# A hybrid encoder layer on eight cores: the low parts of weight and token tiles made by VectorE over the raw tiles

## The chip, the cores and the metric

The kernel runs on all 8 cores of one Trainium2 chip. A core has TensorE (PE; PEld is its weight load), VectorE (DVE), ScalarE (ACT), GpSimd (POOL) and SyncE (SP), each with its own instruction stream; they wait for each other by semaphores only. Nothing passes between cores: each takes its inputs from memory and writes its own 256 of the 2048 tokens. The metric is the device time of the slowest core in microseconds. The profile is of one execution, of its slowest core (core 5).

## The reference

One layer over x (2048 tokens, 1024 channels), all in float32:

```python
h = rmsnorm(x, norm_w)
proj = einsum('bsd,de->bse', h, w_in)          # 6176 columns: u_p, z_p, q, k, v, z_d, logits
y_pool = pool_mixer(u_p, ...) * silu(z_p)      # windowed means, a map per group
qkv = silu(depthwise_conv5(q, k, v))
y_dn = deltanet(q, k, v, g, beta)              # forward and backward, chunks, 8 heads of 128
x = x + concat(y_pool, y_dn * silu(z_d)) @ w_out
return rmsnorm(x, final_norm_w)
```

In the delta rule each chunk needs the inverse of a lower triangular matrix (unit diagonal plus products of its keys with decays), and a state of 128x128 per head goes from chunk to chunk.

## The kernel before

**Who computes what.** Each core runs the scan of both directions up to its own 256 tokens, so it projects keys and values of all 2048 tokens, and the rest only of its own. The tokens stand in seven blocks of 256 (260 columns with halo) and the own block (272). The projection is cut into units: one weight tile of 1024x128 by one block. 88 weight tiles give 160 units; a key or value tile serves two or four units of the first stage and two of the second, a query tile and each tile of the third stage serve one.

**Products in three parts.** TensorE multiplies in its fast 32-bit format. So each operand is split into a high part (its rounded copy, made by ScalarE) and a low part (raw minus high), and each of a unit's 8 contraction steps is three matmuls: w_hi by x_hi, w_hi by x_lo, w_lo by x_hi (L248, 24 to a unit). A tile is loaded by SyncE into w_raw (L235), ScalarE writes w_hi (L221), GpSimd subtracts and writes w_lo (L227), TensorE waits for w_lo. The raw tile has one slot in the first stage and two later; w_hi and w_lo have two slots each, then three. A load waits until GpSimd has made the low part of the tile that was in its slot.

**The stages.** The *first stage* (to about 306 us) normalises the token blocks in rounds. In a round VectorE scales a block (L665), ScalarE makes its high part, GpSimd its low part (L540, L536 for the front half of block 0), and up to six units of earlier blocks run. Each unit is evacuated by ScalarE, convolved by VectorE with four steps of 256 columns (L268), passed through SiLU, and for a key squared and summed by TensorE (L589). The *second stage* (to about 830 us, 72 units) runs beside the scan, the *third* (to about 1050 us, 24 units) beside the scan of the core's own chunks; the *output stage* follows.

**A step of the scan.** It handles four heads of two chunks at a time in 13 numbered places. VectorE makes the triangular matrix (sc_lt, L1351); SyncE writes it to memory and loads its diagonal blocks; GpSimd inverts them row by row (L1405 to L1417, two operations of some 0.3 us for each of 14 rows); SyncE stores them and loads them back as sc_tm and sc_x_odd (L947 to L958); TensorE and VectorE join them in three levels (L1036, L1324, L1081, L1335). GpSimd also adds the mask to the decays (L1441) and in the third stage scales the queries (L1448).

**What sets the order.** Everything is written out by hand. `spread` cuts the units' matmuls over the places of the steps by the numbers of SHARE, and says at which place a unit ends (`ends`). ScalarE and GpSimd take a tile's next split at that place, GpSimd's being places 4 to 7 inside an inversion; SyncE's loads stand at the same places between its loads and stores for the scan. VectorE's convolutions stand at the next of six places, CALM. Each engine's queue is strictly in order.

## Time and profile before

| | |
|---|---|
| median of 3 runs | 1128.56 us (1123.24 to 1133.4) |
| the profiled execution | 1124.73 us; span 1122.9 us; cores 1101.7 to 1122.9 us |
| busy | PE 971.3 (86%), DVE 755.5 (67%), ACT 639.4 (57%), POOL 502.7 (45%) |
| mean granted clock of core 5 | 0.942 |
| w_hi on ScalarE, L221 | 88 of 1.064 us |
| load of a weight tile, 512 KB | 4.3 us from issue to landing |
| mask addition on GpSimd, L1441 | 36 of 1.376 us |
| scaling on VectorE, L665, 260 columns | 0.484 us in the median |

The busy time of PE overlaps between matmuls, so a PE that is 99% busy may still have a matmul every 0.12 us or every 0.22 us: the granted clock tells which. In a table by windows the first number is the length of the stretch, then the busy time of each engine in it, the granted clock, the busy share of the DMA engines and GB/s. A wait names the engine and line that stood, what released it, the sum, the number of times and the longest.

### The profile page before, as it was taken

How to read it: one execution, taken by the hardware profiler on the slowest of the kernel's cores; microseconds unless marked ns; L12 is line 12 of the kernel's file. 1: busy time of each engine (PE TensorE's matmuls, PEld its weight loads, DVE VectorE, ACT ScalarE, POOL GpSimd, SP SyncE). 2: the span in 40 equal slices, each digit the busy share in tenths (PEclk: the TensorE clock that was granted, in tenths of full speed). 3: DMA queues.
4: the chain of work that ended last, by engine and by line, in shares of the span. 5: the costliest groups of instructions: out<-in, count | busy, mean ns of one | idle time of the engine just before them, and what ended most of it. 6: DMA issues, size and time to landing. Idle time of an engine off the chain costs nothing. (4 is left out here: it accounts for less than half of the span.)

```text
span 1122.9 us, 21970 instructions; the slowest of 8 cores (1101.7 to 1122.9 us)
## 1 busy us (share of the span) xinstructions
PE 971.3 (86%) x8110; PEld 906.3 (81%) x8110; DVE 755.5 (67%) x1488; ACT 639.4 (57%) x1440; POOL 502.7 (45%) x713
## 2 busy tenths in 40 slices
PE   2799799979786998999999898988778988899887
PEld 1688688879785997988999897888778877889765
DVE  3889878789744577887777595687845453553584
ACT  4677677337454565666777576576535544434662
POOL 2344444111247543675366457445726656651010
PEclk9899989989977898999999998999979998899899
DMA  6644333222364455445653565565464465532562
GB/s 187 173 121 137 110 86 90 77 71 81 88 155 117 135 163 142 133 132 149 170 155 93 171 193 150 159 176 135 116 205 129 129 198 130 147 112 70 169 222 96
DMA packets 176138, 153.66 MB, mean 137 GB/s; under 512 B 56080, under 2 KB 143520, under 8 KB 175008
## 3 DMA queue, kind: packets, MB, share of 16 engines
q1 hardware_dynamic: 150128, 138.23, 43.3%
q10 hardware_dynamic: 25904, 14.03, 4.1%
q8 instruction: 65, 1.06, 0.4%
q14 instruction: 41, 0.34, 0.1%
HBM read 115.23 MB, written 36.99 MB: 136 GB/s over the span
## 5 line engine op out<-in xcount | busy, mean ns | idle before, releaser
L227 POOL TENSOR_TENSOR w_lo<-w_raw,w_hi 128x1024 fp32r<-128x1024 f32 x88 | 214.5, 2440 | 345.1 <-ACT w_hi L221 343.5
L268 DVE SCALAR_TENSOR_TENSOR be_acc<-own_raw,vecs_sb,be_acc 128x256 f32<-128x256 f32 x288 | 214.9, 750 | 31.4 <-ACT be_acc L256 23.6
L268 DVE SCALAR_TENSOR_TENSOR fi_acc<-fi_row,vecs_sb,fi_acc 128x256 f32<-128x256 f32 x256 | 177.8, 705 | 35.5 <-ACT fi_acc L256 28.4
L248 PE MATMUL bank<-fi_x_hi,w_hi 128*128 128x260 f32 x512 | 153.1, 299 | 3.7 <-POOL fi_x_lo L540 3.4
L248 PE MATMUL bank<-fi_x_hi,w_lo 128*128 128x260 f32 x512 | 148.7, 290 | 0.0
L248 PE MATMUL bank<-fi_x_lo,w_hi 128*128 128x260 f32 x512 | 148.6, 290 | 0.0
L248 PE MATMUL bank<-x_late_hi,w_hi 128*128 128x260 f32 x384 | 116.6, 304 | 18.9 <-POOL w_lo L227 10.5
L221 ACT ACTIVATE w_hi<-w_raw 128x1024 fp32r<-128x1024 f32 x88 | 93.7, 1064 | 53.2 <-DMA w_raw<-in_w_tiles 53.2
L248 PE MATMUL bank<-x_own_hi,w_hi 128*128 128x272 f32 (+1 forms) x384 | 115.8, 302 | 7.8 <-POOL w_lo L227 7.8
L248 PE MATMUL bank<-x_own_lo,w_hi 128*128 128x272 f32 (+1 forms) x384 | 115.6, 301 | 0.0
L248 PE MATMUL bank<-x_late_lo,w_hi 128*128 128x260 f32 x384 | 114.9, 299 | 0.0
L248 PE MATMUL bank<-x_late_hi,w_lo 128*128 128x260 f32 x384 | 114.9, 299 | 0.0
L248 PE MATMUL bank<-x_own_hi,w_lo 128*128 128x272 f32 (+1 forms) x384 | 114.7, 299 | 0.0
L248 PEld LDWEIGHTS bank<-fi_x_hi,w_hi 128*128 128x128 f32 x512 | 101.2, 198 | 4.9 <-issue 4.2
L248 PEld LDWEIGHTS bank<-fi_x_lo,w_hi 128*128 128x128 f32 x512 | 101.1, 197 | 0.2
L248 PEld LDWEIGHTS bank<-fi_x_hi,w_lo 128*128 128x128 f32 x512 | 100.7, 197 | 0.0
L248 PEld LDWEIGHTS bank<-x_late_hi,w_hi 128*128 128x128 f32 x384 | 76.6, 199 | 20.8 <-POOL w_lo L227 11.0
L1415 POOL TENSOR_TENSOR sc_t_blocks<-sc_t_blocks,sc_product 64x14 f32<-64x14 f32 (+6 forms) x252 | 77.6, 308 | 19.7
L1413 POOL TENSOR_TENSOR sc_product<-sc_l_blocks,sc_t_blocks 64x14 f32<-64x14 f32 (+6 forms) x252 | 74.2, 294 | 18.7
L248 PEld LDWEIGHTS bank<-x_own_hi,w_hi 128*128 128x128 f32 x384 | 73.9, 192 | 10.0 <-POOL w_lo L227 8.7
L1405 POOL TENSOR_SCALAR sc_t_blocks<-sc_l_blocks 64x256 f32<-64x256 f32 x18 | 20.2, 1122 | 128.5 <-DMA sc_l_blocks<-l_rows 128.5
L248 PEld LDWEIGHTS bank<-x_late_lo,w_hi 128*128 128x128 f32 x384 | 76.3, 199 | 1.1
(236 smaller groups left out, 2287.5 us busy)
## 6 DMA issues: line engine op xcount, KB each, us to landing
w_raw<-in_w_tiles SPq DMA_DIRECT2D x88, 512.0 KB, 4.3
sc_k<-kvq_rows SPq DMA_DIRECT2D x36, 256.0 KB, 4.3
sc_dmat<-gc_rows SPq DMA_DIRECT2D x36, 256.0 KB, 5.8
l_rows<-sc_lt SPq DMA_DIRECT2D x36, 256.0 KB, 5.3
sc_tm<-t_rows SPq DMA_DIRECT2D x36, 256.0 KB, 4.7
sc_v<-kvq_rows SPq DMA_DIRECT2D x36, 256.0 KB, 6.6
kvq_rows<-be_acc ACTq DMA_DIRECT2D x69, 128.0 KB, 3.4
kvq_rows<-fi_acc SPq DMA_DIRECT2D x64, 128.0 KB, 3.4
```

The costliest lines, as they stand in the source:

```text
L221: act.activation(sh.w_hi[weight_slot(t)][:, :, :], sh.w_raw[raw_slot(t)][:, :, :], ACT.Copy).then_inc(sh.w_hi_done, 1)
L227: pool.tensor_tensor(sh.w_lo[weight_slot(t)][:, :, :], sh.w_raw[raw_slot(t)][:, :, :], sh.w_hi[weight_slot(t)][:, :, :].bitcast(F32), ALU. ...
L248: last = pe.matmul(bank[:, 0:width], w[:, k, :], v[:, k, part], start=(m == 0), stop=(m == 3 * KT - 1))
L268: dve.scalar_tensor_tensor(acc, row[:, at + tap:at + tap + OWN], sh.conv(x.block, tap, CONV_TILE[x.kind] + x.h), acc, ALU.mult, ALU.add).t ...
L1405: chained(pool.tensor_scalar(t[:, :, :], l_turned[:, :, :].rearrange("q s c -> q c s"), -1.0, None, ALU.mult))
L1413: chained(pool.tensor_tensor(product, l_turned[:, s, s + 1:SUB].unsqueeze(2).broadcast_to(shape), t[:, s, 0:s].unsqueeze(1).broadcast_to(s ...
L1415: chained(pool.tensor_tensor(t[:, s + 1:SUB, 0:s], t[:, s + 1:SUB, 0:s], product, ALU.subtract))
```

## The change

- The low parts of all weight tiles are made by VectorE. In the first stage the subtraction stands ahead of the convolution of the last unit of the tile two before it; in the second behind the convolution of the last unit of the tile three before; in the third at that place too, ahead of the window sums.
- The low parts of the token blocks 1 to 6 are made by VectorE as well, behind the convolution of the unit at which GpSimd made them. GpSimd keeps the front half of block 0 and the own block.
- w_lo is written over w_raw: the two names have the same space. There are three such slots in the first stage and five later, in the space that one or two raw and two or three low slots took. w_hi keeps two and three slots.
- A load waits for the load before last (same semaphore) and for TensorE to have left the tile whose low part is in the slot, and no longer for a low part. It is issued for the tile 3 ahead in the first stage (as before), and 4 ahead later (5 before).

```diff
@@ -154,21 +154,21 @@
 RING_FIRST, RING = 2, 3
-assert N_TILES_FIRST % RING_FIRST == 0
+LOW_FIRST, LOW = 3, 5
+assert N_TILES_FIRST % RING_FIRST == 0 and N_TILES_FIRST % LOW_FIRST == 0
 
...
 
-def raw_slot(t):
-
-    ahead = N_TILES_FIRST + RING_FIRST
-    return 0 if t <= ahead else (t - ahead) % 2
-
-
-RAW_BEFORE = [[b for b in range(t) if raw_slot(b) == raw_slot(t)] for t in range(len(TILES))]
-LAST_IN_SLOT = {t: max([b for b in range(t) if weight_slot(b) == weight_slot(t)], default=None) for t in range(len(TILES))}
+def low_slot(t):
+
+    return t % LOW_FIRST if t < N_TILES_FIRST else (t - N_TILES_FIRST) % LOW
+
+
+LAST_IN_SLOT, LAST_IN_LOW = ({t: max([b for b in range(t) if slot(b) == slot(t)], default=None) for t in range(len(TILES))}
+                             for slot in (weight_slot, low_slot))
 SQUARED = [u for u in range(N_FIRST, N_BESIDE) if UNITS[u].kind in "kq"]
@@ -213,26 +213,41 @@
 
+def low_ring(nc, sh, scope, slots):
+
+    for n in slots:
+        with nc.sbuf_tensor(f"w_raw{n}", [P, KT, P], F32) as raw:
+            sh.w_raw.append(raw)
+        sh.w_lo.append(scope.enter_context(nc.sbuf_tensor(f"w_lo{n}", [P, KT, P], F32R)))
+
+
+def raw_weight(sh, t):
+
+    return sh.w_raw[low_slot(t)][:, :, :]
+
+
 def split_weight_high(act, sh, t):
 
-    act.wait_ge(sh.w_in[raw_slot(t)], (len(RAW_BEFORE[t]) + 1) * 16)
+    act.wait_ge(sh.w_in[t % 2], (t // 2 + 1) * 16)
     if LAST_IN_SLOT[t] is not None:
         act.wait_ge(sh.unit_ps, LAST_UNIT[LAST_IN_SLOT[t]] + 1)
-    act.activation(sh.w_hi[weight_slot(t)][:, :, :], sh.w_raw[raw_slot(t)][:, :, :], ACT.Copy).then_inc(sh.w_hi_done, 1)
-
-
-def split_weight_low(pool, sh, t):
-
-    pool.wait_ge(sh.w_hi_done, t + 1)
-    pool.tensor_tensor(sh.w_lo[weight_slot(t)][:, :, :], sh.w_raw[raw_slot(t)][:, :, :], sh.w_hi[weight_slot(t)][:, :, :].bitcast(F32),
-                       ALU.subtract).then_inc(sh.w_lo_done, 1)
+    act.activation(sh.w_hi[weight_slot(t)][:, :, :], raw_weight(sh, t), ACT.Copy).then_inc(sh.w_hi_done, 1)
+
+
+def split_weight_low(dve, sh, t):
+
+    dve.wait_ge(sh.w_hi_done, t + 1)
+    dve.tensor_tensor(sh.w_lo[low_slot(t)][:, :, :], raw_weight(sh, t), sh.w_hi[weight_slot(t)][:, :, :].bitcast(F32),
+                      ALU.subtract).then_inc(sh.w_lo_done, 1)
 
...
 
-    if RAW_BEFORE[t]:
-        sp.wait_ge(sh.w_lo_done, RAW_BEFORE[t][-1] + 1)
-    sp.dma_start(sh.w_raw[raw_slot(t)][:, :, :], a["w_tiles"][TILES[t], :, :, :]).then_inc(sh.w_in[raw_slot(t)], 16)
+    if t >= 2:
+        sp.wait_ge(sh.w_in[t % 2], t // 2 * 16)
+    if LAST_IN_LOW[t] is not None:
+        sp.wait_ge(sh.unit_ps, LAST_UNIT[LAST_IN_LOW[t]] + 1)
+    sp.dma_start(raw_weight(sh, t), a["w_tiles"][TILES[t], :, :, :]).then_inc(sh.w_in[t % 2], 16)
 
@@ -403,13 +418,13 @@
                         if LAST_UNIT[UNITS[u].tile] == u and u + 1 < N_FIRST:
-                            load_weight(sp, a, sh, UNITS[u].tile + RING_FIRST + 1)
+                            load_weight(sp, a, sh, UNITS[u].tile + LOW_FIRST)
                 sp.wait_ge(gct_done, 2)
...
                 store(N_FIRST - 1)
-                load_weight(sp, a, sh, N_TILES_FIRST + RING_FIRST)
+                load_weight(sp, a, sh, N_TILES_FIRST + LOW_FIRST - 1)
                 for n in range(NACC):
@@ -527,28 +542,10 @@
 
-                def low(b):
-                    if b == SB0:
-                        pool.wait_ge(cleared, 4 * 16)
-                    hi, lo = sh.x_parts(b)
-                    if b == 0:
-                        pool.wait_ge(front_hi, 1)
-                        pool.tensor_tensor(lo[:, FRONT, :], raw(0)[:, FRONT, :], hi[:, FRONT, :].bitcast(F32), ALU.subtract
-                                           ).then_inc(x_ready, 1)
-                        return
-                    pool.wait_ge(x_hi, b + 1)
-                    pool.tensor_tensor(lo, raw(b)[:, :, :], hi.bitcast(F32), ALU.subtract).then_inc(x_ready, 1)
-
-                for r, units in enumerate(rounds):
-                    if r in (0, 1):
-                        split_weight_low(pool, sh, r)
-                    if r < NBS and not units:
-                        low(r)
-                    for i, u in enumerate(units):
-                        if LAST_UNIT[UNITS[u].tile] == u:
-                            split_weight_low(pool, sh, UNITS[u].tile + 2)
-                        if r < NBS and i == lead(r):
-                            low(r)
+                hi, lo = sh.x_parts(0)
+                pool.wait_ge(front_hi, 1)
+                pool.tensor_tensor(lo[:, FRONT, :], raw(0)[:, FRONT, :], hi[:, FRONT, :].bitcast(F32), ALU.subtract
+                                   ).then_inc(x_ready, 1)
 
@@ -673,6 +670,13 @@
 
+                def low(b):
+                    if b == SB0:
+                        dve.wait_ge(cleared, 4 * 16)
+                    hi, lo = sh.x_parts(b)
+                    dve.wait_ge(x_hi, b + 1)
+                    dve.tensor_tensor(lo, raw(b)[:, :, :], hi.bitcast(F32), ALU.subtract).then_inc(x_ready, 1)
+
                 n = [0]
@@ -756,12 +760,18 @@
                         scale(r)
+                    if r in (0, 1):
+                        split_weight_low(dve, sh, r)
                     if r + 1 < NB and not units:
...
                             reduce(r + 1)
+                        if LAST_UNIT[UNITS[u].tile] == u:
+                            split_weight_low(dve, sh, UNITS[u].tile + 2)
                         convolve(dve, sh, u, row[u % NROW], acc[u % NACC][:, :])
+                        if r < NBS and i == lead(r):
+                            low(r)
                         if r == NB and i == LOGITS_AT - 1:
@@ -1544,15 +1554,15 @@
                 step_loads(sp, sh, sc, -2, lambda q: None)
-                for t in (N_TILES_FIRST + RING, N_TILES_FIRST + RING + 1):
+                for t in range(N_TILES_FIRST + LOW_FIRST, N_TILES_FIRST + LOW):
                     load_weight(sp, a, sh, t)
...
                             t = UNITS[u].tile
-                            if LAST_UNIT[t] == u and t + RING + 2 < len(TILES):
-                                load_weight(sp, a, sh, t + RING + 2)
+                            if LAST_UNIT[t] == u and t > N_TILES_FIRST and t + LOW - 1 < len(TILES):
+                                load_weight(sp, a, sh, t + LOW - 1)
 
@@ -1630,16 +1640,8 @@
                 step_pool(pool, sh, sc, -2, lambda q: None)
-                split_weight_low(pool, sh, N_TILES_FIRST + RING - 1)
                 for i, n in enumerate(STEPS_FIRST):
-                    def fill(q):
-                        for j in ends[i, q]:
-                            u = first_unit + j
-                            t = UNITS[u].tile
-                            if LAST_UNIT[t] == u and t + RING < len(TILES):
-                                split_weight_low(pool, sh, t + RING)
-
-                    step_pool(pool, sh, sc, n, fill)
+                    step_pool(pool, sh, sc, n, lambda q: None)
 
@@ -1725,10 +1727,14 @@
 
+                split_weight_low(dve, sh, N_TILES_FIRST + RING - 1)
                 for i, n in enumerate(STEPS_FIRST):
...
                             conv(j)
+                            t = UNITS[first_unit + j].tile
+                            if LAST_UNIT[t] == first_unit + j and t + RING < len(TILES):
+                                split_weight_low(dve, sh, t + RING)
                         if q == 2 and i and squared[i - 1]:
@@ -1765,8 +1771,8 @@
                             t = UNITS[first_unit + j].tile
-                            if t + RING + 2 < len(TILES):
-                                load_weight(sp, a, sh, t + RING + 2)
+                            if t + LOW - 1 < len(TILES):
+                                load_weight(sp, a, sh, t + LOW - 1)
 
@@ -1799,13 +1805,7 @@
                 for i, n in enumerate(STEPS_OWN):
-                    def fill(q):
-                        for j in ends[i, q]:
-                            t = UNITS[first_unit + j].tile
-                            if t + RING < len(TILES):
-                                split_weight_low(pool, sh, t + RING)
-
-                    step_pool(pool, sh, sc, n, fill)
+                    step_pool(pool, sh, sc, n, lambda q: None)
 
@@ -1852,6 +1852,9 @@
                         for j in convolved[i, q]:
+                            t = UNITS[first_unit + j].tile
+                            if t + RING < len(TILES):
+                                split_weight_low(dve, sh, t + RING)
                             if j in pooled:
...
```

The first place is VectorE's stream in the second round of the first stage (units 1 to 6): scaling of a block (fi_x_raw), the two sums of squares (fi_squares, fi_ss), the convolution steps (fi_acc). Before:

```order
L665 SCALAR_TENSOR_TENSOR fi_x_raw<-fi_x_raw,vecs_sb,fi_rstd 128x260 x8
L268 SCALAR_TENSOR_TENSOR fi_acc<-fi_row,vecs_sb,fi_acc 128x256 x8
L651 TENSOR_TENSOR fi_squares<-fi_squares 128x4x260
L656 TENSOR_TENSOR fi_ss<-fi_squares 128x2x260
L268 SCALAR_TENSOR_TENSOR fi_acc<-fi_row,vecs_sb,fi_acc 128x256 x16
```

and now:

```order
L662 SCALAR_TENSOR_TENSOR fi_x_raw<-fi_x_raw,vecs_sb,fi_rstd 128x260 x8
L240 TENSOR_TENSOR w_lo<-w_raw,w_hi 128x1024
L283 SCALAR_TENSOR_TENSOR fi_acc<-fi_row,vecs_sb,fi_acc 128x256 x8
L648 TENSOR_TENSOR fi_squares<-fi_squares 128x4x260
L653 TENSOR_TENSOR fi_ss<-fi_squares 128x2x260
L240 TENSOR_TENSOR w_lo<-w_raw,w_hi 128x1024
L283 SCALAR_TENSOR_TENSOR fi_acc<-fi_row,vecs_sb,fi_acc 128x256 x8
L240 TENSOR_TENSOR w_lo<-w_raw,w_hi 128x1024
L283 SCALAR_TENSOR_TENSOR fi_acc<-fi_row,vecs_sb,fi_acc 128x256 x4
L678 TENSOR_TENSOR fi_x_lo<-fi_x_raw,fi_x_hi 128x8x260
L283 SCALAR_TENSOR_TENSOR fi_acc<-fi_row,vecs_sb,fi_acc 128x256 x4
```

Three weight tiles and one token block have come in between the same scalings, sums and 24 convolution steps.

The second place is GpSimd's stream in the third stage, from the end of one inversion (L1417, now L1427) to the beginning of the next (L1405, now L1415). Before:

```order
L1417 COPY sc_x_blocks<-sc_t_blocks 32x256
L227 TENSOR_TENSOR w_lo<-w_raw,w_hi 128x1024
L1441 TENSOR_TENSOR sc_dmat<-sc_dmat,consts_sb 128x512 x2
L1448 TENSOR_TENSOR sc_qs_0<-sc_q,sc_eb 128x512
L1448 TENSOR_TENSOR sc_qs_1<-sc_q,sc_eb 128x512
L227 TENSOR_TENSOR w_lo<-w_raw,w_hi 128x1024 x3
L1405 TENSOR_SCALAR sc_t_blocks<-sc_l_blocks 64x256
```

and now:

```order
L1427 COPY sc_x_blocks<-sc_t_blocks 32x256
L1451 TENSOR_TENSOR sc_dmat<-sc_dmat,consts_sb 128x512 x2
L1458 TENSOR_TENSOR sc_qs_0<-sc_q,sc_eb 128x512
L1458 TENSOR_TENSOR sc_qs_1<-sc_q,sc_eb 128x512
L1415 TENSOR_SCALAR sc_t_blocks<-sc_l_blocks 64x256
```

The four tiles between the two inversions are gone; those within an inversion are gone too.

The third place is VectorE's stream in the same stage, from the join of the first level (sc_tm) to the last join of the step (sc_xm); ow_win and m are the window sums. Now:

```order
L1334 TENSOR_TENSOR sc_m_both<-bank,consts_sb 128x256
L1345 TENSOR_TENSOR sc_tm_0<-sc_tm_0,bank 128x8x32
L1345 TENSOR_TENSOR sc_tm_1<-sc_tm_1,bank 128x8x32
L240 TENSOR_TENSOR w_lo<-w_raw,w_hi 128x1024
L1840 TENSOR_TENSOR ow_win<-ow_row 128x271
L1840 TENSOR_TENSOR ow_win<-ow_win 128x269
L1840 TENSOR_TENSOR ow_win<-ow_win 128x265
L1840 TENSOR_TENSOR ow_win<-ow_win 128x257
L1847 TENSOR_TENSOR ow_win<-ow_win,cores_sb 128x8 x2
L1849 SCALAR_TENSOR_TENSOR m<-ow_win,ow_row 128x256
L1326 COPY sc_m_last<-bank 64x256 x2
L1345 TENSOR_TENSOR sc_xm<-sc_xm,bank 64x4x64 x2
```

Before, the row of w_lo was not there, and the rest stood in the same order.

## Rows read from the trace of the kernel before

**Rows 1.** windows by stage: columns, then busy us of each engine in the stretch.
```profile
core 5: us, PE busy (x) PEld busy (x) DVE busy (x) ACT busy (x) POOL busy (x), PEclk, DMA share, GB/s
30.00:306.00 276.00, 246.52 (x1830) 227.62 (x1828) 232.69 (x365) 170.54 (x320) 90.56 (x31) 0.95 0.36 104
306.00:830.00 524.00, 463.17 (x4179) 443.95 (x4180) 361.84 (x785) 322.43 (x813) 281.44 (x477) 0.93 0.54 149
830.00:1050.00 220.00, 194.03 (x1819) 184.32 (x1817) 101.51 (x260) 96.66 (x256) 118.53 (x193) 0.95 0.45 127
```

**Rows 2.** costliest groups (busy us, mean ns), then single lines (ns min/median/max).
```profile
L227 POOL TENSOR_TENSOR w_lo<-w_raw,w_hi 128x1024 fp32r<-128x1024 f32 x88 | 214.5, 2440 | 345.1 <-ACT w_hi L221 343.5
L268 DVE SCALAR_TENSOR_TENSOR be_acc<-own_raw,vecs_sb,be_acc 128x256 f32<-128x256 f32 x288 | 214.9, 750 | 31.4 <-ACT be_acc L256 23.6
L268 DVE SCALAR_TENSOR_TENSOR fi_acc<-fi_row,vecs_sb,fi_acc 128x256 f32<-128x256 f32 x256 | 177.8, 705 | 35.5 <-ACT fi_acc L256 28.4
...
L2054 DVE TENSOR_TENSOR ou_w_lo<-ou_raw,ou_w_hi 128x1024 fp32r<-128x1024 f32 x16 | 19.3, 1222 | 8.9 <-ACT ou_w_hi L1932 8.9
...
L268 DVE SCALAR_TENSOR_TENSOR fi_acc<-fi_row,vecs_sb,fi_acc x256: 469/485/4809, 40.3 to 306.2; 128x256 f32<-128x256 f32 x128
...
L540 POOL TENSOR_TENSOR x_late_lo<-fi_x_raw,x_late_hi x3: 4664/4680/4732, 125.3 to 185.5; 128x2080 fp32r<-128x2080 f32 x3
```

**Rows 3.** timeline (start us, us), VectorE then GpSimd.
```profile
40.33 6.37 DVE L268 SCALAR_TENSOR_TENSOR fi_acc<-fi_row,vecs_sb,fi_acc 128x256 f32<-128x256 f32 x4
...
39.94 4.92 POOL L540 TENSOR_TENSOR fi_x_lo<-fi_x_raw,fi_x_hi 128x2080 fp32r<-128x2080 f32 x1
```

**Rows 4.** windows, columns as in rows 1: two rounds of the first stage, its end.
```profile
68.00:95.00 27.00, 25.53 (x194) 22.89 (x194) 22.26 (x32) 20.21 (x37) 12.48 (x4) 1.00 0.43 127
95.00:122.00 27.00, 25.38 (x193) 22.67 (x192) 26.07 (x34) 20.17 (x37) 12.81 (x4) 1.00 0.43 128
242.00:302.00 60.00, 59.69 (x486) 59.45 (x484) 51.82 (x97) 31.69 (x71) 9.76 (x4) 0.97 0.29 81
```

**Rows 5.** waits of TensorE, whole span: us in total, times, longest.
```profile
PE bank L1036 <- DMA sc_x_odd<-x_rows: 20.8, 8, 4.1
PE bank L248 <- POOL w_lo L227: 18.7, 7, 5.5
PE bank L589 <- ACT fi_sq L475: 12.2, 6, 5.9
PE bank L1081 <- DVE sc_m_both L1324: 6.6, 6, 1.6
```

**Rows 6.** windows, columns as in rows 1: single steps of the scan.
```profile
473.00:507.00 34.00, 32.46 (x316) 30.89 (x316) 29.48 (x64) 23.67 (x61) 20.18 (x36) 1.00 0.57 162
507.00:543.00 36.00, 33.30 (x326) 31.99 (x325) 28.36 (x61) 24.58 (x63) 21.19 (x36) 1.00 0.51 132
656.00:699.00 43.00, 37.48 (x338) 35.89 (x338) 31.04 (x73) 30.92 (x79) 26.00 (x38) 0.93 0.62 180
699.00:738.00 39.00, 36.66 (x334) 35.08 (x334) 26.45 (x57) 23.46 (x58) 20.61 (x36) 0.95 0.49 142
858.00:895.00 37.00, 33.91 (x324) 32.14 (x325) 18.72 (x55) 16.24 (x41) 19.88 (x37) 1.00 0.51 146
895.00:939.00 44.00, 35.78 (x320) 34.06 (x319) 20.96 (x57) 19.55 (x52) 31.59 (x45) 0.92 0.50 144
```

**Rows 7.** waits of SyncE's queue: us in total, times, longest.
```profile
SPq L235 <- POOL w_lo L227: 427.7, 67, 17.0
```

**Rows 8.** chain of waits (start us, us, what) near 931 us.
```profile
931.19 2.35 POOL w_lo L227
933.56 0.33 SPq L235
```

**Rows 9.** timeline of GpSimd: the same operation twice in one inversion.
```profile
414.63 0.44 POOL L1413 TENSOR_TENSOR sc_product<-sc_l_blocks,sc_t_blocks 64x54 f32<-64x54 f32 x1
417.28 0.28 POOL L1413 TENSOR_TENSOR sc_product<-sc_l_blocks,sc_t_blocks 64x54 f32<-64x54 f32 x1
```

13 lines of the change are left out of this document (6 added, 7 removed).

## The prediction

> **What bounds the kernel now.** I read the windows by stage first, then TensorE's waits, then the durations behind them. TensorE is busy 246.5 of 276 us in the first stage (30 to 306 us), 463.2 of 524 in the second (306 to 830) and 194.0 of 220 in the third (830 to 1050) [rows 1]. So it sets the time, except where it stands and where its clock is at 1.2 instead of 2.4 GHz (a mean of 0.93 to 0.95). What makes it stand is listed: 18.7 us for w_lo from GpSimd, 20.8 us for the DMA of the inverted blocks (sc_x_odd), 12.2 us for the squares behind VectorE's convolution [rows 5].
>
> Behind all three lies GpSimd's low part of a weight tile: 88 of 2.44 us each, and GpSimd stands 345 us ahead of them waiting for the high part [rows 2]. In the second and third stage it stands or works there with the inversion queued behind. SyncE is held as well: its load of a tile waits 427.7 us in 67 waits for w_lo, up to 17 us [rows 7], and the stores and loads of the inverted blocks are queued behind that load. The chain of waits shows it once in full: w_lo 2.35 us at 931.19, then the weight load that waited for it, and only then the stores of the block inverted before 931 [rows 8].
>
> The third price is on VectorE. One step of the convolution takes 0.485 us in the median, the mean is 0.705 and 0.750 us, the longest 4.8 us [rows 2]. While GpSimd made the 4.92 us low part at 39.94, four steps from 40.33 took 6.37 us instead of 1.94 [rows 3]. So the two engines exclude each other there. Over the first stage that is 177.8 - 256 x 0.485 = 53.6 us, over the second 214.9 - 288 x 0.485 = 75.2 us; the second sum holds stops by GpSimd's mask additions too, which stay.
>
> **The change part by part.**
>
> *VectorE gets the low parts.* The same 128x1024 subtraction is in the trace on VectorE at 1.22 us (L2054) [rows 2]: 88 x 1.22 = 107 us. The six token blocks are 2080 wide, no such row on VectorE: 2080/1024 x 1.22 = 2.48 us each, 15 us; above by GpSimd's own 4.68 us (28 us), below by 1.22 (7 us). I take 2.5 by the nearest row. Added: 122 us. Taken off: between 53.6 (first stage only) and 128.8 us of stops; I take 110, since about three quarters of the second sum should be w_lo's by GpSimd's time (40 x 2.44 = 98 us there, against about 36 mask additions of half that). VectorE's work grows by about 12 us in 1123: its load stays, only its place changes.
>
> *First stage.* A round of six units takes 27 us, with VectorE busy 22.3 and 26.1 us, TensorE 25.5 and 25.4 at full clock [rows 4]. Without its stops VectorE's round is six convolutions of 4 x 0.485 (11.6), eight scalings of about 0.49 (3.9) and two sums (about 2), together 17.6; three tiles (3.7) and a block (2.5) make it 23.8. Before it was a mean of 24.2. The gain is small there: what goes is single stops of 2 to 4.8 us that reached TensorE through the squares (12.2 us, [rows 5]) and the slow clock after them. New is that w_lo stands ahead of the convolution of a tile's last unit and waits for ScalarE's 1.06 us high part, that low(b) waits for the block's high part, and that the first w_lo stands ahead of the second block's sums: +1.2 us at the start. At the end of the stage (242 to 302) TensorE is at 59.7 of 60 with VectorE at 51.8: nothing to win. I take 12 of squares and slow clock, less 1: **-11 us**, between 0 and -20.
>
> *Second stage.* Of the twelve steps from 315 to 774 us six run at PEclk 1.00 and take 34 to 36 us, mean 35.5; the six others 39 to 43, mean 41.0 (the ends of both groups) [rows 6]. The work is the same. The long ones are those with a wait for w_lo (5.5 us at most), for sc_x_odd (4.1 at most) and the slow clock after it. All three lose their cause: w_lo is no longer behind an inversion, an inversion is rid of the one or two pieces of 2.44 us inside it and of those ahead of it, and SyncE's loads wait only for a slot whose tile TensorE has left. Six steps x 5.5 = 33 us at most; some are VectorE's and stay, so 26, and 2 at the boundary: **-28 us**, between -8 (w_lo's waits alone) and -45.
>
> *Third stage.* One tile per unit, so four to five w_lo per step. The first steps take 37 us and less, the ones with the chain of [rows 8] 44 us at the same TensorE work (33.9 and 35.8 busy) [rows 6]. Two such steps give 2 x 7: **-14 us**, between -5 and -24.
>
> *Edits priced at nothing.* More slots in the same space (raw and low share one): no instruction. The load's wait for an earlier load of its parity has long been met: it has a tile's time, over 5 us, against a landing time of 4.3. In the stages beside the scan w_lo stands behind the convolution of its tile's last unit, two to eleven of a step's 13 places ahead of TensorE's need; two places hold at least some 3 us, and its own time is 1.22. That is the cover; where it is gone TensorE waits for the rest, up to 3 us, in the query tiles.
>
> Sum: 1124.7 (this execution) - 11 - 28 - 14 = **1072 us**. The execution lies 4 us under the median of 1128.6, so the median may come out some us higher; I leave it at 1072.
>
> **A rule against the change.** GpSimd's product of 64x54 takes 0.44 us at 414.63, while a convolution runs on VectorE, and 0.28 us three operations on, when none does [rows 9]: VectorE holds GpSimd up too, 0.16 us for each small operation. The Trainium skill, "SBUF — State Buffer", section "SBUF: two separate sides", says that the shared pair of ports is an exclusive lock for the whole of an instruction, with VectorE operations of two SBUF inputs among its users. The new w_lo is one, four times as wide as the convolution. If it stops the inversion for its whole length, 1.22 us stands in the inversion where 2.44 stood, and half of the second and third stage's gain is left: 1124.7 - 11 - 21 = 1093 us. It is the second rival.
>
> **The rivals.**
> - *All slow steps go, and the clock with them* (12%). Steps at 34 us instead of 35.5, the first stage at 25.5 us a round: -20, -40, -22 give 1043 us. For it: PEclk 1.00 in every quick step. Against: TensorE's waits for VectorE remain.
> - *GpSimd is held by VectorE's w_lo* (14%): 1093 us, as above. Against: an inversion spans only a third of a step, so only one tile in three falls on it.
> - *Only TensorE's waits for w_lo go* (10%), everything else being covered by other chains: 1124.7 - 18.7 = 1106 us. For it: GpSimd's waits for the high part would be those of an idle engine. Against: [rows 7, 8].
> - *VectorE becomes the bound* (8%, the other side). In the scan, joins of inverted blocks go TensorE, VectorE, TensorE; w_lo stands between them at up to six places of a step. If the joins set the pace, 62 x 1.22 = 76 us come onto the path, against 35 gained: 1166 us. It decides once VectorE comes to a join later than TensorE's products. Against: in spite of steps stopped for 2 us and more, TensorE waits just 6.6 us for the mask of a join, 1.6 at most [rows 5].
> - *The change doesn't do what it says* (4%): SyncE stands at its other waits and loads come as late as before. Then only VectorE's relief counts, about 1115 us.
>
> **How the numbers follow.** My forecast has 52%, its own range 1055 to 1090. The range for 8 in 10 takes in the two lower and upper neighbours: 1045 to 1112. A change of 1% is 11 us, which is what a measurement of this kernel can tell. Faster by over 1% (under 1117) are the forecast, the first three rivals and half of the last, 90%; I leave 86% since each rests on the same reading. Within 1%: 7%. Slower: 7%.
>
> **What would show each step.** Right: convolution steps of 0.49 us mean in the first stage and none above 3 us; TensorE's waits for w_lo under 3 us in all, for sc_x_odd under 8; SyncE's waits at the weight load below 100 us and by TensorE; nearly all steps of the second stage at PEclk 1.00 and 34 to 37 us; the third stage under 208 us. Wrong: convolution steps still long (then it was not GpSimd's w_lo); w_lo on VectorE well over 1.22 us; small GpSimd operations of over 1 us (the lock); waits of TensorE for sc_m_both, sc_tm or w_lo from VectorE that grow past 20 us. The forecast falls as a whole if the second stage, which carries half of it, stays above 515 us.

## The result: 37 us faster, of 53 forecast

| | before | after |
|---|---|---|
| median of the runs compared | 1125.9 us (1122.5 to 1133.4, 4 runs) | 1088.93 us (1085.43 to 1091.98, 4 runs) |
| ratio | | 0.9655, 95% interval 0.9614 to 0.9696 |
| span of the profiled core; of all cores | 1122.9; 1101.7 to 1122.9 us | 1088.1 (core 6); 1069.0 to 1088.1 us |
| first, second, third stage, mean of 8 cores | 281.7, 506.2, 226.9 us | 266.6, 490.5, 224.7 us |

The predicted time was 1072 us, its range 1045 to 1112: the time lies in it, and the sign was right. Medians here and below are over all runs of a kernel, ratios over those alone in which neither half of the chip ran slower at a lower clock than the other, against runs of before made beside them. The stages are measured on each core between the same instructions (first unit, first scan step, first step of the core's own chunks, first weight tile of the output stage); the output stage takes 66 to 68 us in both. So the first stage gave 15 us (forecast 11), the second 16 (forecast 28), the third 2 (forecast 14). The page of after, busy time by engine:

```profile
PE 963.5 (89%) x8110; PEld 899.5 (83%) x8110; DVE 724.7 (67%) x1582; ACT 636.9 (59%) x1440; POOL 284.1 (26%) x619
```

VectorE has 94 instructions more and 31 us less to do. Four of its groups show why; they answer to [rows 2]:

```profile
L283 DVE SCALAR_TENSOR_TENSOR be_acc<-own_raw,vecs_sb,be_acc 128x256 f32<-128x256 f32 x288 | 156.0, 544 | 22.9 <-ACT be_acc L271 15.2
L283 DVE SCALAR_TENSOR_TENSOR fi_acc<-fi_row,vecs_sb,fi_acc 128x256 f32<-128x256 f32 x256 | 122.0, 484 | 16.2 <-ACT fi_acc L271 9.2
L240 DVE TENSOR_TENSOR w_lo<-w_raw,w_hi 128x1024 fp32r<-128x1024 f32 x88 | 111.4, 1266 | 75.9 <-ACT w_hi L234 75.8
L1317 DVE COPY sc_lt_pack<-sc_lt 128x256 f32<-128x256 f32 x72 | 18.2, 294 | 0.0
```

A convolution step takes 0.484 us in the mean of the first stage, where it took 0.705, and by the durations of the line the longest is 0.489 us:

```profile
L283 DVE SCALAR_TENSOR_TENSOR fi_acc<-fi_row,vecs_sb,fi_acc x256: 477/485/489, 41.9 to 291.9; 128x256 f32<-128x256 f32 x128
```

TensorE's longest waits answer to [rows 5]. No wait for w_lo is left among them, the wait for the inverted blocks (sc_x_odd) fell from 20.8 to 9.0 us, and there is a new one, for sc_r:

```profile
PE bank L1658 <- ACT be_sq L1605: 12.2, 3, 6.7
PE bank L984 <- PEq L1553: 11.2, 1, 11.2
PE bank L994 <- DVE sc_r L1284: 9.6, 4, 7.3
PE bank L1046 <- DMA sc_x_odd<-x_rows: 9.0, 3, 4.0
PE bank L1091 <- DVE sc_m_both L1334: 6.3, 7, 1.8
PE bank L586 <- ACT fi_sq L490: 4.6, 4, 1.2
```

SyncE's waits answer to [rows 7]. Ahead of the weight load it stood 427.7 us for GpSimd's w_lo. Now it stands there 23.2 us for TensorE and 12.5 us for an earlier load; but at L957, the store of the inverted blocks, the 58.0 us of before have become 240.4:

```profile
SPq L957 <- POOL sc_x_blocks L1427: 240.4, 18, 16.6
```

Two other stores took over a part as well: that of the first stage's rows (L388, 176.2 us, 75.8 before) and that of the triangular matrix (L915, 112.5 us, 38.0 before).

**Where the missing gain went.** The timeline of core 6 in the third stage shows it in one piece (start, length, engine, line; in brackets how long the engine had stood, and for what; the rows between are left out):

```profile
823.26 0.59 SPq L968 DMA_DIRECT2D sc_x_odd<-x_rows  x1
823.95 1.02 SPq L250 DMA_DIRECT2D w_raw<-in_w_tiles  x2
830.93 1.06 ACT L234 ACTIVATE w_hi<-w_raw 128x1024 fp32r<-128x1024 f32 x1 [7.88 <-DMA w_raw<-in_w_tiles]
832.02 1.23 DVE L240 TENSOR_TENSOR w_lo<-w_raw,w_hi 128x1024 fp32r<-128x1024 f32 x1 [11.66 <-ACT w_hi L234]
834.38 2.16 DVE L1284 SCALAR_TENSOR_TENSOR sc_r<-bank,tables,sc_vp 128x128 f32<-128x128 f32 x8
835.55 3.76 PE L994 MATMUL bank<-sc_r,sc_xm 128*128 128x128 f32 x16 [7.33 <-DVE sc_r L1284]
```

Read it downwards. SyncE issues two tiles at 823.95, right behind the last transfer of the inverted blocks: it had stood at their store, and the loads of the step's last places were queued behind. ScalarE stands 7.88 us for a tile, VectorE 11.66 us for ScalarE's high part, and behind VectorE's subtraction and window sums stand the products sc_r, for which TensorE waits 7.33 us. The chain of waits has the same piece 150 us on:

```profile
970.44 4.62 DMA x_rows<-sc_x_blocks
975.51 0.59 SPq L968
976.14 0.60 SPq L964
976.78 0.59 SPq L968
977.47 6.09 DMA w_raw<-in_w_tiles
983.64 0.92 issue
984.55 1.13 ACT sc_r L1178 x4
```

**Theory A**: the rest of the gain is in these late tiles. A load of before waited for GpSimd, but went out five tiles ahead; now it goes four ahead, and nothing holds SyncE until it comes to the store, where it stands with the loads behind it. **Theory B**: VectorE's own 1.27 us per tile lie on the path of the joins. **Theory C**: VectorE's w_lo holds GpSimd's inversion. A fourth possibility is in the page of after: a tile lands later. From 292 us on its median time from issue to landing is 6.6 us, where it was 4.5 before.

### The profile page after: what moved, and what is told of

Read it like the earlier page. It is cut to its first block and busy times, and to the rows that moved or that the text cites. A ratio compares the mean times of both kernels' runs of the same rounds, so it can differ in the third digit from the quotient of the medians.

```text
span 1088.1 us, 22036 instructions; the slowest of 8 cores (1069.0 to 1088.1 us)
## 1 busy us (share of the span) xinstructions
PE 963.5 (89%) x8110; PEld 899.5 (83%) x8110; DVE 724.7 (67%) x1582; ACT 636.9 (59%) x1440; POOL 284.1 (26%) x619
## 5 line engine op out<-in xcount | busy, mean ns | idle before, releaser
L283 DVE SCALAR_TENSOR_TENSOR be_acc<-own_raw,vecs_sb,be_acc 128x256 f32<-128x256 f32 x288 | 156.0, 544 | 22.9 <-ACT be_acc L271 15.2
L240 DVE TENSOR_TENSOR w_lo<-w_raw,w_hi 128x1024 fp32r<-128x1024 f32 x88 | 111.4, 1266 | 75.9 <-ACT w_hi L234 75.8
L283 DVE SCALAR_TENSOR_TENSOR fi_acc<-fi_row,vecs_sb,fi_acc 128x256 f32<-128x256 f32 x256 | 122.0, 484 | 16.2 <-ACT fi_acc L271 9.2
L234 ACT ACTIVATE w_hi<-w_raw 128x1024 fp32r<-128x1024 f32 x88 | 93.6, 1063 | 50.3 <-DMA w_raw<-in_w_tiles 50.2
L1415 POOL TENSOR_SCALAR sc_t_blocks<-sc_l_blocks 64x256 f32<-64x256 f32 x18 | 21.4, 1188 | 352.9 <-DMA sc_l_blocks<-l_rows 352.9
L263 PEld LDWEIGHTS bank<-fi_x_hi,w_hi 128*128 128x128 f32 x512 | 99.0, 193 | 4.3 <-issue 4.0
L263 PEld LDWEIGHTS bank<-fi_x_lo,w_hi 128*128 128x128 f32 x512 | 98.9, 193 | 0.3
L263 PEld LDWEIGHTS bank<-fi_x_hi,w_lo 128*128 128x128 f32 x512 | 98.5, 192 | 0.0
L1423 POOL TENSOR_TENSOR sc_product<-sc_l_blocks,sc_t_blocks 64x14 f32<-64x14 f32 (+6 forms) x252 | 87.6, 348 | 19.9
L1425 POOL TENSOR_TENSOR sc_t_blocks<-sc_t_blocks,sc_product 64x14 f32<-64x14 f32 (+6 forms) x252 | 85.4, 339 | 19.7
```

The source lines that it names most:

```text
L234: act.activation(sh.w_hi[weight_slot(t)][:, :, :], raw_weight(sh, t), ACT.Copy).then_inc(sh.w_hi_done, 1)
L240: dve.tensor_tensor(sh.w_lo[low_slot(t)][:, :, :], raw_weight(sh, t), sh.w_hi[weight_slot(t)][:, :, :].bitcast(F32), ALU.subtract).then_in ...
L263: last = pe.matmul(bank[:, 0:width], w[:, k, :], v[:, k, part], start=(m == 0), stop=(m == 3 * KT - 1))
L283: dve.scalar_tensor_tensor(acc, row[:, at + tap:at + tap + OWN], sh.conv(x.block, tap, CONV_TILE[x.kind] + x.h), acc, ALU.mult, ALU.add).t ...
L1415: chained(pool.tensor_scalar(t[:, :, :], l_turned[:, :, :].rearrange("q s c -> q c s"), -1.0, None, ALU.mult))
L1423: chained(pool.tensor_tensor(product, l_turned[:, s, s + 1:SUB].unsqueeze(2).broadcast_to(shape), t[:, s, 0:s].unsqueeze(1).broadcast_to(s ...
```

## The experiments

Stage times are means over the eight cores of the profiled execution. In some executions TensorE's clock was at 0.81 for a while on some cores (last section), which costs such a core 4 to 7 us in the first stage. before and after had none of it in the first stage; the execution of "VectorE / old" had it on all eight cores, from about 232 to 394 us.

| low parts / loads | first | second | third | ratio to before (interval) |
|---|---|---|---|---|
| GpSimd / old (before) | 281.7 | 506.2 | 226.9 | 1 |
| GpSimd / new | 290.2 | 506.4 | 228.4 | 1.0081 (1.0043 to 1.0118) |
| VectorE in the first stage, GpSimd later / new | 267.9 | 502.1 | 229.0 | 0.9865 (0.9836 to 0.9894) |
| GpSimd in the first stage, VectorE later / new | 290.3 | 490.6 | 223.9 | 0.9897 (0.9874 to 0.992) |
| VectorE / old | 271.7 | 484.7 | 208.8 | 0.9533 (0.9493 to 0.9573) |
| VectorE / new (after) | 266.6 | 490.5 | 224.7 | 0.9655 (0.9614 to 0.9696) |
| after, last loads ahead of the store | 266.3 | 466.3 | 214.1 | 0.9402 (0.9375 to 0.943) |
| after, loads five ahead | 268.1 | 470.4 | 207.8 | 0.9433 (0.9387 to 0.9478) |
| after, both | 268.0 | 490.5 | 228.2 | 0.979 (0.9742 to 0.9838) |
| the first of these in the second stage, the other in the third | 266.1 | 468.1 | 213.7 | 0.9361 (0.929 to 0.9431) |
| after, loads issued by ScalarE | 266.6 | 478.2 | 206.8 | 0.9463 (0.9409 to 0.9517) |

### Theory A: the loads ahead of the store

```diff
-    for q in range(4, 10):
+    for q in range(4, POSITIONS):
         fill(q)
     if is_step(e):
         ...
-    for q in range(10, POSITIONS):
-        fill(q)
```

> The changed kernel with one thing moved in SyncE's program: the weight loads of the last three places of a scan step are issued ahead of the store of the inverted blocks instead of behind it. Theory A (the missing gain of the second and third stage went into weight loads that stand behind that store, and so hold ScalarE's w_hi, then VectorE's w_lo and what is queued behind it): ScalarE's waits for w_raw (20.4 us in the second, 20.0 us in the third stage of the changed kernel) and VectorE's waits for w_hi behind them shrink to under a third, the second stage falls from 490 to 475-483 us, the third from 225 to 214-220 us, 1068 to 1080 us in all, ratio to the kernel before 0.949 to 0.960. Theory B (VectorE's own new work on the path of the joins eats the gain) and theory C (GpSimd is held by VectorE's w_lo): nothing over 4 us, ratio 0.962 to 0.970. Against A from another side: the store, now behind one to three loads that wait for TensorE, comes later and TensorE's wait for sc_x_odd grows; then 1090 us or more.

Measured 1059.42 us (1055.81 to 1072.72), ratio 0.9402: 2.6% faster than the changed kernel, and more than any theory gave. The second stage fell by 24 us, the third by 11. The waits of the third stage (797 to 1013 us), of after and then of this kernel:

```profile
ACT w_hi L234 <- DMA w_raw<-in_w_tiles: 20.0, 5, 7.9
DVE w_lo L240 <- ACT w_hi L234: 35.0, 9, 11.7
```

```profile
ACT w_hi L234 <- DMA w_raw<-in_w_tiles: 0.3, 1, 0.3
DVE w_lo L240 <- ACT w_hi L234: 12.7, 8, 3.8
```

TensorE's wait for sc_r is 0.3 us on every core, where after had 6.0 to 11.7. The time to landing did not fall (7.1 us in the median from 292 us on, on the slowest core), so slower transfers alone are not the cause; it is when the loads go out. SyncE's wait at the loads, for TensorE, rose from 23.2 to 145.6 us (37 times), its wait at the store fell from 240.4 to 106.2, and on seven cores sc_x_odd cost TensorE at most 2.3 us (11.4 on the eighth). One edit in one queue gives back the share that the forecast had promised for the second stage (40 us instead of 28). Theory A holds.

### The move without the loads, and the loads without the move

The first kernel has VectorE make all low parts, with the raw ring and the loads of before (`load_weight` again waits for the low part of the tile ahead in its slot, five tiles ahead); the second has the new slots and loads with all low parts on GpSimd.

> The low parts on VectorE everywhere, as changed, but with the raw tiles and the loads as in the kernel before (one and two raw slots, a low ring as deep as the high one, each load waits for the low part of the tile ahead in its slot, five tiles ahead of TensorE). The half of the change that moves the work, without the half that moves the loads. Theory A: SyncE's loads wait for VectorE's w_lo again and stand ahead of the inverted blocks' store in its queue, but that w_lo comes early; look-ahead is a tile longer: the second stage 482 to 498 us and the third 218 to 230 us, 1085 to 1100 us, ratio 0.963 to 0.977. If the rings carry the gain by themselves: near the kernel before, 1115 us or more, ratio 0.988 and up.

> The other half of the change by itself: three and five slots and loads that wait for TensorE alone, with all low parts, tiles and tokens, still on GpSimd at their old places. It closes the square with the kernel before (old loads, GpSimd), the changed one (new loads, VectorE) and the old rings with VectorE (first, second, third stage 272, 485, 209 us). If the two halves add up (loads from that square: first stage -5, second +5, third +16 us), the time is the kernel before's plus 14 to 16 us: ratio 1.01 to 1.02. From the two kernels with one half of the low parts back on GpSimd (290 us in the first stage, 502 and 229 in the others): 1133 to 1140 us by the slowest core, the same. If the loads relieve GpSimd's chain after all, as the prediction had it: a ratio under 0.98.

The move alone measured 1073.9 us (1070.98 to 1077.67), ratio 0.9533. That is 1.3% faster than the whole change, and better than expected: the third stage takes 208.8 us, below the expected 218. Its first two stages hold the 0.81 clock on every core, so 271.7 against 266.6 us in the first says nothing against the old loads: a core at full clock would have been 4 to 7 us quicker there. SyncE stands as long as before at the load (337.0 us), for VectorE's w_lo now. But the tiles are a tile's time earlier for it: ScalarE's waits for w_raw are 22.1 us in all (50.2 in after), and TensorE's wait for sc_r is 2.1 us at most on any core. The loads alone measured 1135.94 us (1126.97 to 1157.49), ratio 1.0081: slower than before, as the added halves had said, if a little less. (The halves' -5 us in the first stage was that clock.) So the change is a gain of 4.7% or a little more by the move, and a loss of about 1% by the loads that came with it.

### The move, by stages

> The changed kernel with the low parts of the tiles of the second and third stage back on GpSimd at their old places; rings, loads and the first stage as changed. By the prediction's steps the move out of GpSimd is worth most of what the second and third stage gained (15.7 and 2 us): all three theories give a slower kernel than the changed one, but by different amounts. Theory A: the loads no longer wait for w_lo, so a part of SyncE's relief stays: 1095 to 1105 us, ratio 0.970 to 0.981. Theory B (VectorE's w_lo eats the gain of the second and third stage): VectorE is rid of 62 x 1.27 us, and the time is 1080 to 1090, ratio 0.958 to 0.966. Theory C (the lock): about as the changed kernel with the third stage back at 227 us, 1090 to 1100.

> The changed kernel with the low parts of the first stage, tiles and tokens, back on GpSimd at their old places; the three slots and the loads as changed. If the first stage's gain of 15 us is VectorE's stops beside GpSimd's low parts, as predicted: the first stage is back at 278 to 283 us, its convolution steps are back at a mean of 0.70 us with the longest over 4 us, the other stages stay at 490 and 225, 1102 to 1106 us, ratio 0.977 to 0.983. If the gain is the earlier loads instead: the first stage stays at 266 to 270 us, ratio 0.964 to 0.969.

With the later low parts on GpSimd: 1112.15 us (1111.4 to 1112.93), above what all three theories gave. The second stage is 502.1 us and the third 229.0. SyncE stands 28.4 us for TensorE at the load here too, and 264.2 us at the store: relieving it at the load alone is worth 4 us in the second stage and nothing in the third. With those of the first stage on GpSimd: 1115.35 us (1113.12 to 1116.77). The expected mechanism is there, by the durations of its convolution line:

```profile
L283 DVE SCALAR_TENSOR_TENSOR fi_acc<-fi_row,vecs_sb,fi_acc x256: 472/485/4796, 38.6 to 314.8; 128x256 f32<-128x256 f32 x128
```

but the stage takes 290 us, not 278 to 283. Six cores had TensorE's clock at 0.81 for part of it, which accounts for some 4 us; the two others took 287.6. So with GpSimd's low parts three slots are about 6 us worse than one. Why was not tried. With the new loads and full clock the move out of GpSimd is worth about 21 us in the first stage (287.6 to 266.6). With the old loads 10 us show (281.7 to 271.7), and 14 to 17 is an estimate at full clock, from the 4 to 7 us above.

### How deep, and both

```diff
-    if LAST_UNIT[t] == u and t > N_TILES_FIRST and t + LOW - 1 < len(TILES):
-        load_weight(sp, a, sh, t + LOW - 1)
+    if LAST_UNIT[t] == u and t + LOW < len(TILES):
+        load_weight(sp, a, sh, t + LOW)
```

(and the same in the third stage; the second kernel has the edit above as well)

> The changed kernel with the load of a tile issued five tiles ahead instead of four in the second and third stage: it is issued where TensorE ends the tile five before it, in whose slot it goes. The store of the inverted blocks stays where it is. Theory A has two parts, the place of the store and the depth; this changes the depth alone. If depth matters: ScalarE's waits for w_raw fall from 40 us to under 15, the third stage from 225 to 208-215, the second from 490 to 478-486, ratio 0.945 to 0.957. If the place of the store alone matters: a load still stands behind the store for as long as before, ratio 0.960 to 0.969. Against it: SyncE now waits for TensorE at each load (a tile's whole time where it waited 4.9 us at most), and what is behind it, the stores and loads of the inverted blocks, comes later: TensorE's waits for sc_x_odd and sc_tm grow, ratio 0.965 or more.

> Both: loads of the last places ahead of the store, and five tiles ahead. With the hoist alone the second stage took 461 to 469 us and the third 204 to 229, 206 on the quickest four cores and 229 on the slowest; SyncE stood 145 us at the loads, for TensorE. If loads are still late in the third stage of the slow cores, depth takes the third stage to 204-212 us on all cores and the time to 1035-1048, ratio 0.920 to 0.932. If the store, now behind loads that wait a tile longer for TensorE, comes later: TensorE waits over 10 us for sc_x_odd, and the ratio is 0.940 or more.

Depth alone: 1065.1 us (1059.15 to 1080.44), ratio 0.9433; a little better than expected (0.945 to 0.957). ScalarE's waits for w_raw fell to 16.1 us (12.3 in the second, 3.8 in the third stage), and the third stage takes 205 to 212 us on every core. Both together: 1108.74 us (1099.09 to 1145.98), ratio 0.979, the branch in which the cures collide. Each by itself takes the tile out of its lateness; together they make SyncE stand for TensorE in front of the store. SyncE and TensorE in this kernel:

```profile
SPq L249 <- PE bank L263: 307.9, 54, 13.8
PE bank L1044 <- DMA sc_x_odd<-x_rows: 31.5, 10, 5.3
```

Every core waits 21 to 37 us for sc_x_odd there, as much as before the change or more (19 to 28 us by core; [rows 5]). The queue has a limit on either side: a load behind the store comes too late, and a load that waits for TensorE ahead of the store holds the store.

### Theory B: the price of VectorE's own work

```diff
+    part = slice(0, KT) if t < N_TILES_FIRST else slice(0, 1)
-    dve.tensor_tensor(w_lo[:, :, :], raw_weight(sh, t), w_hi[:, :, :], ALU.subtract)
+    dve.tensor_tensor(w_lo[:, part, :], raw_weight(sh, t)[:, part, :], w_hi[:, part, :], ALU.subtract)
```

This is the kernel with the loads ahead of the store. In the second and third stage TensorE multiplies w_hi in place of the seven eighths left out (not shown here), so the results of these stages are not the reference's.

> Prices VectorE's own work by itself (theory B). It is the kernel with the three loads moved ahead of the store (ratio 0.940), in which VectorE makes only one eighth of each low part in the second and third stage, 128x128 instead of 128x1024; the seven other thirds of a TensorE product take w_hi in its place, so the matrix products are as many and as wide, and the waits stand where they stood. The values of these stages are not the reference's. VectorE is rid of 62 x about 1 us. If VectorE's low parts are on the path of the joins: each of 17 steps is 2 us or more shorter, ratio 0.905 to 0.925. If they are covered: ratio 0.935 to 0.943. Between: the share of the 62 us that it shows is what is not covered.

Measured 1056.39 us (1045.04 to 1066.77), ratio 0.933 (0.9274 to 0.9385), against 0.9402 with the whole low parts. The interval reaches the other's, so the total leaves it open, but the stages agree core by core: the second took 453.6 to 460.4 us (mean 456.3 against 466.3). In the third, the cores at full clock took 206.8 against 209.8. A narrow part takes 0.397 us in the mean, so VectorE is rid of some 56 us (64 x 0.87), and the stages gain about 13. But the edit takes GpSimd's stops away too: its products take 291 and 311 ns in the mean, where the kernel with whole low parts has 337 and 335. So the 13 us are for theories B and C together, and how they are shared was not measured. Both are small beside what the loads gave.

### By which queue the late tiles reached TensorE

VectorE's low part goes one place later, which is mostly behind sc_r and sc_lt. The second kernel has the same edit on the combined kernel below.

```diff
 def fill(q):
+    while late:
+        split_weight_low(dve, sh, late.pop(0))
     for j in convolved[i, q]:
         ...
-            split_weight_low(dve, sh, t + RING)
+            late.append(t + RING)
```

> The changed kernel, loads and all, with VectorE's low part of a tile one place of the step later in the second and third stage, which is mostly behind sc_r and sc_lt instead of ahead of them; ring and loads untouched, so the weight tiles come as late as in the changed kernel. It tells by which engine the late tiles reached TensorE. If through VectorE's queue (w_lo waits for w_hi, and the products sc_r that TensorE waits for stand behind it): the 7 us waits of TensorE for sc_r go, the second stage falls from 490 to 478-485 us and the third from 225 to 212-220, ratio 0.948 to 0.958. If through ScalarE's queue (w_hi itself waits for the tile, with the evacuations behind it): both stages stay, ratio 0.962 to 0.970. If w_lo now comes too late for TensorE: new waits of TensorE for w_lo, ratio above 0.970.

> The candidate with the cured loads, and VectorE's low parts one place later on top. With the tiles there in time, w_lo waits for nothing long and its place should matter only by the 1.27 us it takes ahead of the joins' products: if VectorE's work is covered (the kernel with one eighth of each low part showed 0.7% at most), within 0.5% of the candidate without it. More than 1% faster: it was VectorE's order after all that held the joins. Slower by over 1%: w_lo comes too late for the query tiles, where a tile is used soonest.

On the changed kernel: 1087.95 us (1086.81 to 1089.17) against 1126.63 of before, 0.966 without an interval, so the same in all. Underneath, the stages differ: the second stays (493.1), while the third fell from 224.7 to 215.6 us. In the third stage about half of the lateness came through VectorE's queue, in the second nothing that this shows (490.1 us on the four cores at full clock); there TensorE's waits for be_sq, behind ScalarE, are as long as before (13.3 us, after 12.2). The total hides it: four cores ran the first and the beginning of the second stage at the 0.81 clock in this execution. On the combined kernel: 1075.49 us (1064.42 to 1142.46), too scattered for a verdict; by stages 266.1, 470.4 and 211.6, within 3 us of the kernel without it.

### Versions meant to beat both

> A candidate from what the two single edits gave: in the second stage the last places' weight loads ahead of the store of the inverted blocks, four tiles ahead (466 us there); in the third stage the loads behind the store, five tiles ahead (207 us there). Two loads in the queue's way have different reasons, and each stage gets the cure that does not meet the other's limit. If theory A is complete: second stage 461 to 469 us, third 205 to 212, 1030 to 1048 us, ratio 0.923 to 0.940. If the stages' gains do not add, for instance because TensorE's clock stays at 0.81 after the pause between the two stages as on two cores of the hoisted kernel: third stage 220 to 229 on those cores, ratio 0.938 to 0.950.

> The changed kernel with the weight loads of the second and third stage taken out of SyncE's queue: ScalarE issues the load of tile t+2 right behind the high part of tile t, where it has already waited for TensorE to leave the slot (the three high slots and the five raw slots come free at the same tile) and for the earlier load of the same parity. So the depth is five tiles, no load stands behind the store of the inverted blocks, and no store stands behind a load. With both on SyncE the two limits met (ratio 0.979, TensorE's waits for sc_x_odd 31.5 us); here they can't. Theory A: second stage 461 to 470 us, third 203 to 212 on cores whose clock does not stay at 0.81, ratio 0.920 to 0.940, TensorE's waits for sc_x_odd under 5 us and ScalarE's for w_raw under 15. Against it: 55 issues on ScalarE's queue take about 0.1 us each or more ahead of evacuations that TensorE's banks wait for, or the high part comes up to a place later than SyncE's own load would; then the tiles come about as late as in the changed kernel: 0.950 or more.

Loads ahead of the store in the second stage and five ahead in the third: 1059.1 us (1046.0 to 1123.86), ratio 0.9361. Its second stage is the expected one (468.1 us), and so is the third on the four cores at full clock (209.0); the four others, at 0.81 for part of it, had 218.3. It can't be told from the single edit with 0.9402. Issued by ScalarE, right behind the high part two tiles earlier:

```diff
     act.activation(sh.w_hi[...], raw_weight(sh, t), ACT.Copy).then_inc(sh.w_hi_done, 1)
+    if t >= N_TILES_FIRST + RING and t + 2 < len(TILES):
+        act.dma_start(raw_weight(sh, t + 2), w_tiles[TILES[t + 2], :, :, :]).then_inc(sh.w_in[t % 2], 16)
```

with SyncE's loads of these stages taken out, this gave 1063.33 us (1058.26 to 1079.09), ratio 0.9463, outside the expected 0.920 to 0.940. ScalarE's wait for w_raw is gone altogether and the third stage is the shortest of all, 206.8 us. ScalarE issues 59 loads for it, of 0.35 us each in the median. But TensorE waits again for the inverted blocks, 6 to 17 us by core:

```profile
PE bank L1048 <- DMA sc_x_odd<-x_rows: 16.6, 9, 3.6
SPq L966 <- DMA x_rows<-sc_x_blocks: 47.3, 18, 5.7
```

The second of these lines is SyncE's wait for the stores to land, 32.1 us in after. The transfers themselves seem to take longer beside the earlier loads; no run measured that by itself.

## Why the time fell in the predicted range, and which steps were off

The range held by its width: of 53 us forecast for the three stages 33 came. The first stage gave 4 us more than forecast, the two others gave 24 less, so a miss on one side was made smaller by one on the other.

- **What bounds**: TensorE, where it stands and where its clock is low. Held: its busy time is nearly that of before (971.3 and 963.5 us) while the span is 35 us shorter, and the versions with shorter waits are the faster ones.
- **VectorE's added work**: 122 us forecast; 88 x 1.266 = 111.4 and 14.0 for the six token blocks (2.32 us each, forecast 2.5). Taken off: 110 forecast; by the convolution 55.8 + 58.9 = 115. That VectorE ended 31 us lower, not 12 higher, is from groups that the prediction left out, among them the copy to sc_lt_pack (72, from 0.416 to 0.294 us), a window step of 128x8 (16, from 0.580 to 0.168) and the sums of squares (7, from 1.286 to 0.700).
- **First stage, -11**: measured -15.1, by the mechanism named. The wait for the squares went from 12.2 to 4.6 us, and VectorE is busy 21.6 and 23.0 us in the two rounds of [rows 4] (forecast 23.8).
- **Second stage, -28**: measured -15.7. The waits for w_lo went, those for sc_x_odd only in part (9.0 us, where under 8 was the sign of being right). The term that failed is "all three lose their cause". The steps 8 to 10 (counted from 0) stayed long on the profiled core (40, 47 and 40 us), now of late tiles, so "nearly all steps at 34 to 37 us" did not come. With the queue mended the stage gave 40 us, and those steps 36.
- **Third stage, -14**: measured -2.2. This step missed: the two long steps of [rows 6] lost GpSimd's w_lo from their chain and got w_raw in its place. With loads in time it gives 13 to 20 us.
- **The edits priced at nothing**: here lies the error. The reach of the loads, five tiles to four, and the place of the last ones behind the store are missing from that list, so they cost nothing in the sum, with the two to eleven places ahead of TensorE as cover. That cover is counted from ScalarE's high part; the tile itself was not there. What the list does say of a load was off too: its wait for an earlier load came to 12.5 us in 4 waits, up to 4.9, and the landing time of 4.3 us became 6.1 in the page of after. The signature asked for SyncE's wait at the load under 100 us and by TensorE, and it came true (23.2) while most of the wait had moved on, to the store above all. A wait that vanishes at one instruction of an in-order queue has to be looked for at the next.
- **The change doesn't do what it says** (4%, 1115 us) named what happened to SyncE: it stands at its other waits and the loads come late. Its time was 26 us too high, since TensorE's waits for w_lo went all the same and those for sc_x_odd were halved. The mechanism had the lowest chance of all.
- **Only TensorE's waits for w_lo go** (1106 us): the time is 17 us below it, and other waits fell as well.
- **The rival of GpSimd held by w_lo** (1093 us) came closest to the time, but by another cause. Its mechanism is real and small: GpSimd's products took 348 and 339 ns in the mean where they took 294 and 308, 21 us in all, 1.2 per inversion. Single ones stand in the chain of waits of after at the length of one w_lo:

```profile
958.69 1.19 POOL sc_t_blocks L1425
965.61 1.18 POOL sc_product L1423
```

  The Trainium skill, "SBUF — State Buffer", section "SBUF: two separate sides", says that such an operation is blocked for the whole of the other; these rows agree. It doesn't cost half of the gain: with w_lo on VectorE and the loads ahead of the store, the second stage alone gives 40 us.
- **VectorE as the bound** (1166 us) did not come: 13 us of 56 show at most. **All slow steps go** (1043 us): its second stage of 466 us is what the loads ahead of the store reach, its total no version did.

## What to carry to other kernels

Moving work off an engine pays twice when that engine also slows its neighbour: here 110 us of subtractions cost VectorE nothing, since as much went in stops. When a wait in an in-order queue is removed, write down what the queue stands at next and what is behind that; a prefetch that is queued behind a long wait comes late, and one that waits for its buffer ahead of a store holds the store. Try such a move with the old loads as well: half of this change was worth more than the whole.

## What the runs showed of the hardware

**A third level of TensorE's clock, by pairs of cores.** After a stop, TensorE comes back at 0.50 (1.2 GHz) and then at 1.00 (2.4 GHz). On some cores it then goes to 0.81 a few us later, while fully busy. The kernel with loads five ahead, in four windows of 2 us (length, TensorE's busy time and matmuls, granted clock, share of DMA, GB/s), on core 5 and then on core 6:

```profile
222.00:224.00 2.00, 0.00 (x0) 0.76 0.20 72
226.00:228.00 2.00, 2.00 (x11) 0.50 0.00 0
230.00:232.00 2.00, 2.00 (x19) 1.00 0.00 0
236.00:238.00 2.00, 2.00 (x19) 1.00 0.08 23
```

```profile
222.00:224.00 2.00, 0.00 (x0) 0.62 0.64 246
226.00:228.00 2.00, 2.00 (x11) 0.50 0.00 0
230.00:232.00 2.00, 2.00 (x19) 1.00 0.00 0
236.00:238.00 2.00, 2.00 (x17) 0.81 0.00 0
```

Same program, same busy time, 19 matmuls against 17. On core 6 it lasts, with stretches at 0.50 after further stops, from 234 to 396 us, on into the second stage, and ends while TensorE is fully busy: 0.81 in 394 to 396 us, 1.00 in 398 to 400. It costs a core 4 to 7 us in the first stage (266.4 against 273.0 in this kernel). In the third, in the kernel with the loads ahead of the store, two cores had it from 766 to 928 us and took 227.3 us against 209.8. In the profiled executions it always came on both of a pair (cores 0 and 1, 2 and 3, 4 and 5, 6 and 7), on one pair or on several. before had none, after 9 to 12 us on cores 4 to 7. It can account for the scatter of the fastest versions: a gain of 20 us in the third stage shows in the slowest core only if no pair has it. The Trainium skill, "TensorE: Matmul & The Clock Gate", section "Part 1: The HAM clock gate (the "warmup" mystery)", names a peak-current limit of 13/16 for a whole die; the 0.81 agrees with that figure; the pairs don't agree with the whole die, as in the kernel above cores 6 and 7 have it and cores 4 and 5 don't.

**Whom GpSimd stops.** VectorE operations that read only SBUF, and ran beside GpSimd's low parts, got shorter once these were gone, copies of one input among them (0.416 to 0.294 us for 128x256). Those that read a bank did not: sc_r 343 and 343 ns, sc_tm 417 and 417. The Trainium skill, "SBUF — State Buffer", section "SBUF: two separate sides", names among the operations that GpSimd can lock out those with two SBUF inputs and fp32 copies from SBUF to SBUF; the rows agree.
